# Three norms and the opening of a two-layer decoder kernel: squares moved behind the next unit, weights split early, filler passes on TensorE

## The chip, the cores and the metric

One Trainium2 chip, one of its cores, one launch of one kernel. The metric is the device time of the execution in microseconds (us). TensorE (PE, with its weight loads as PEld), VectorE (DVE), ScalarE (ACT), GpSimd (POOL) and SyncE (SP, which here only issues DMAs) each work through a row of instructions of their own, in program order, and wait for each other on semaphores.

## The reference

A decoder of two layers (an RG-LRU layer, then a sliding-window attention layer) and after it a third block with an mLSTM, a Fourier mixer and 16 experts, on 512 tokens of width 1024, in float32. The change touches the norms of the two layers. Cut to those:

```python
def rms_norm(x, g):
    xf = x.astype(jnp.float32)
    y = xf * lax.rsqrt(jnp.mean(xf * xf, axis=-1, keepdims=True) + EPS)
    return (y * g.astype(jnp.float32)).astype(x.dtype)
...
    for l in range(DEPTH):
        hn = rms_norm(h, norm_mix_pre[l])
        ...
        mixed = jnp.concatenate([y, m_out], axis=-1) @ w_out[l]
        h = h + rms_norm(mixed, norm_mix_post[l])
        f = swiglu_ffn(rms_norm(h, norm_ffn_pre[l]), w_ffn_in[l], w_ffn_out[l])
        h = h + rms_norm(f, norm_ffn_post[l])
        if l == N_A_LAYERS - 1:
            kv = rms_norm(h, norm_kv) @ w_kv_shared
```

So between two matrix products stand two norms one behind the other: that of the product just made (over the 1024 features of each token), the addition to the residual h, and the norm of the sum before the next product.

## The kernel before, in words

**Layout.** Activations lie with features on the 128 partitions and the 512 tokens along the free axis, in 8 chunks `X[:, k, :]`. `bank[0]` to `bank[7]` are the eight PSUM banks of 128x512.

**Three passes.** Each product is made of three fast passes: a float32 operand is split into a high part (a cast to fp32r, by ACT) and a low part (the value less its high part, by DVE), and `three_pass` adds high*high, high*low and low*high. Weights arrive in halves of 128x1024 in `ring[0]` and `ring[1]`; `split_high` and `split_low` split a half into the slot `wh[:, s]`, `wl[:, s]`. `ring[2]` and `ring[3]` are a second pair; `Early` loads and splits both halves of one unit through them into a buffer of its own.

**Units.** `stream` runs over the units of a matrix; a unit is two halves of 24 passes of 512 columns each. Its argument `fused` is an object whose `first_unit` computes unit 0 together with the norm in front of it, `early` an `Early` that holds unit 1.

**A norm at the seam.** The last unit of the product before (`rows_closing`) finishes chunk by chunk. `rows_root` squares each chunk on ACT, adds the squares on DVE, sums them over the partitions by one-column passes against `ones` (four, one for each 128 tokens), takes root and reciprocal, and `spread_passes` brings the four columns of roots back to all partitions by four passes against the identity, into `bank[0]`. `Transition.first_unit` then runs over the chunks: `scale` and `add` on DVE put the scaled chunk into the residual X, `highs` on ACT and `lows` (ACT and POOL, twice DVE) split X times the next norm's gain, `square` on ACT and `pair` on DVE start the sum of squares of the second norm, `sums` puts four one-column passes on PE after every second chunk. The root of the second norm (`root`, `spread`) is only needed where the products are taken out of their banks (`evacuate`), since it is a factor for each token.

**The places.** There are three such seams: the first mixing product to the first feed-forward (`mix_out` to `ffn(0)`), the first feed-forward to the keys and values of layer two, and the second mixing product to the second feed-forward. `Opening` is what stands at the program's start: it turns the tokens to features by 32 passes against the identity, and then runs chunk by chunk: square, high part, low part, four one-column sums on PE, products of unit 0. `memory_part` is side work between its units.

**What sets the order.** No scheduler: the rows of the engines are written out by hand in program order, as are the waits.

Of the kernel before, what the change touches and what calls it, by code (L numbers as in the profile page):

```python
# [128 lines left out]
def program(nc, I, out):  # L129
# [4 lines left out]
    with top:  # L134
# [62 lines left out]
        slot_split, slot_used = [0, 0], [0, 0]  # L197
# [8 lines left out]
        def load_half(src, i, s):  # L206

            g = loads[0]
            loads[0] += 1
            ap, view = src(i, s)  # L210
            if g >= 2:
                SP.wait_ge(split_done.sem, g - 1)
            load(sp, landed[s], view(ring[s][:, :]), ap)
# [9 lines left out]
        def split_low(s):  # L223

            V.wait_ge(high_done.sem, split_done.n + 1)
            V.tensor_tensor(wl[:, s, :], ring[s][:, :], wh[:, s, :].bitcast(F32),  # L226
                            ALU.subtract).then_inc(split_done.sem, 1)
# [13 lines left out]
        class Early:  # L241


            def __init__(self, name, src, unit, at):
                self.src, self.unit = src, unit
# [4 lines left out]
            def load(self, *after):  # L250
                sp.need(*after)
                for s in range(2):
                    ap, view = self.src(self.unit, s)
                    load(sp, landed[2 + s], view(ring[2 + s][:, :]), ap)

            def split(self, s, *after):
                act.need(*after)
                S.wait_ge(landed[2 + s].sem, landed[2 + s].n)
                S.copy(self.high[:, s, :], ring[2 + s][:, :]).then_inc(self.high_line.sem, 1)
                self.high_line.n += 1  # L260
                V.wait_ge(self.high_line.sem, self.high_line.n)
                V.tensor_tensor(self.low[:, s, :], ring[2 + s][:, :], self.high[:, s, :].bitcast(F32),
                                ALU.subtract).then_inc(self.split_line.sem, 1)
                self.split_line.n += 1

# [59 lines left out]
        def stream(units, src, products, evacuate=None, side=None, then=None, fused=None, beside=None, paired=None, early=None, closing=None):  # L325
# [3 lines left out]
            for i in range(units):  # L329
# [5 lines left out]
                for s in range(2):  # L335
                    if s in opened:
                        opened.remove(s)
                    elif fused and i == 1:
                        if s == 0:
# [3 lines left out]
                            fused.root()  # L343
# [14 lines left out]
                    elif early and i == 1:  # L358
                        PE.wait_ge(early.split_line.sem, s + 1)
                        products(i, s, False, early).then_inc(used_done.sem, 1)  # L360
# [7 lines left out]
                    if fused and i == 1:  # L368
                        if s == 0:
                            fused.spread()  # L370
                        else:
                            for both in range(2):
                                if early:
# [52 lines left out]
        def columns_products(n, xh, xl, to=0, ready=None):  # L426


            def products(i, s, first, halves=None):
# [5 lines left out]
                for k in range(KC):  # L435
                    if first and ready:
# [6 lines left out]
        def token_products(tiles, xh, xl, to=0, between=None, early=None):  # L443
# [9 lines left out]
            for m in range(tiles):  # L453
# [5 lines left out]
                if m == 0 and between:  # L459
                    between()  # L460
# [153 lines left out]
        def rows_root(floor=None, next_src=None):  # L614
# [2323 lines left out]
```

## Time and profile before

| | |
|---|---|
| three runs, median (lowest to highest) | 1937.38 us (1934.39 to 1938.14) |
| the profiled execution, its own time | 1939.88 us |
| its span, first to last instruction | 1938.3 us |
| PE busy in it | 1803.8 us, 93% of the span |
| mean granted TensorE clock | 0.950 |

The profile is of one execution. A row of the timeline gives start and duration of an instruction (or of several alike, xN, with the time from the first's start to the last's end), its output and input tiles with their shapes, and in brackets the idle time of its engine just before and what ended it. A one-column pass in float32 counts as two records.

### The profile page before, as it was taken

How to read it: one execution, taken by the hardware profiler on the slowest of the kernel's cores; microseconds unless marked ns; L12 is line 12 of the kernel's file. 1: busy time of each engine (PE TensorE's matmuls, PEld its weight loads, DVE VectorE, ACT ScalarE, POOL GpSimd, SP SyncE). 2: the span in 40 equal slices, each digit the busy share in tenths (PEclk: the TensorE clock that was granted, in tenths of full speed). 3: DMA queues.
4: the chain of work that ended last, by engine and by line, in shares of the span. 5: the costliest groups of instructions: out<-in, count | busy, mean ns of one | idle time of the engine just before them, and what ended most of it. 6: DMA issues, size and time to landing. Idle time of an engine off the chain costs nothing.

```text
span 1938.3 us, 25431 instructions
## 1 busy us (share of the span) xinstructions
PE 1803.8 (93%) x9065; PEld 1491.9 (77%) x9065; DVE 1213.7 (63%) x2169; ACT 904.9 (47%) x1470; POOL 150.7 (8%) x155
## 2 busy tenths in 40 slices
PE   7997999999999996899999999799977979999997
PEld 6775778888887864678888888688566868888885
DVE  3544758887423656456876533653574478889888
ACT  3436443232213545453223222342383368888885
POOL 1000010000000100020110000210000210110102
PEclk7999999999999898999999999799998789999999
DMA  4223315455432125024654343420112269999994
GB/s 144 82 78 118 99 51 141 131 147 146 120 98 88 32 66 207 24 86 119 187 172 141 109 121 96 127 58 11 45 45 66 107 234 387 394 386 369 382 373 182
DMA packets 203853, 289.30 MB, mean 149 GB/s; under 512 B 12332, under 2 KB 150548, under 8 KB 203636
## 3 DMA queue, kind: packets, MB, share of 16 engines
q1 hardware_dynamic: 188788, 239.56, 37.3%
q0 software_dynamic: 11920, 36.48, 6.1%
q10 hardware_dynamic: 3056, 12.06, 1.6%
q8 instruction: 58, 0.95, 0.2%
q14 instruction: 31, 0.25, 0.0%
HBM read 271.77 MB, written 21.53 MB: 151 GB/s over the span
## 4 chain that ended last, share of the span: by engine, by line
PE 82%; DVE 8%; ACT 7%; issue 1%; DMA 1%; ACTq 0%; POOL 0%; another core or an unknown queue 0%; DVEq 0%; POOLq 0%
PE bank L200 23%; PE bank L202 23%; PE bank L201 23%; PE bank L69 10%; PE bank L880 1%; DVE tmp L69 1%; PE bank L2421 1%; DVE weights_low L226 1%; ACT squares L69 1%; PE bank L1877 1%; DVE z_and_u L69 1%; ACT weights_high L220 1%; DVE ring L69 1%; DVE X L69 1%; ACT spare L69 1%
## 5 line engine op out<-in xcount | busy, mean ns | idle before, releaser
L226 DVE TENSOR_TENSOR weights_low<-ring,weights_high 128x1024 fp32r<-128x1024 f32 x194 | 236.9, 1223 | 367.3 <-ACT weights_high L220 367.0
L200 PE MATMUL bank<-XH,weights_high 128*128 128x512 f32 x1008 | 404.5, 401 | 14.3 <-DVE XL L69 5.7
L202 PE MATMUL bank<-XH,weights_low 128*128 128x512 f32 x1008 | 397.8, 395 | 0.0
L201 PE MATMUL bank<-XL,weights_high 128*128 128x512 f32 x1008 | 396.7, 394 | 0.0
L220 ACT CAST weights_high<-ring 128x1024 fp32r<-128x1024 f32 x194 | 202.8, 1048 | 384.8 <-PE bank L202 384.4
L200 PEld LDWEIGHTS bank<-XH,weights_high 128*128 128x128 f32 x1008 | 192.2, 191 | 56.9 <-issue 8.1
L202 PEld LDWEIGHTS bank<-XH,weights_low 128*128 128x128 f32 x1008 | 191.8, 190 | 41.4
L201 PEld LDWEIGHTS bank<-XL,weights_high 128*128 128x128 f32 x1008 | 192.5, 191 | 39.0 <-issue 0.5
L2461 DVE TENSOR_TENSOR XL<-ring,XH 128x1024 fp32r<-128x1024 f32 x144 | 169.7, 1218 | 12.1 <-ACT XH L2455 12.1
L2455 ACT CAST XH<-ring 128x1024 fp32r<-128x1024 f32 x144 | 145.2, 1049 | 0.5 <-PE bank L202 0.3
L69 DVE SCALAR_TENSOR_TENSOR squares<-ring,c_silu,squares 128x128 f32<-128x128 f32 x384 | 135.2, 352 | 13.6
L200 PE MATMUL bank<-hidden_high,weights_high 128*128 128x512 f32 x352 | 137.3, 390 | 0.9 <-DVE weights_low L226 0.9
L202 PE MATMUL bank<-hidden_high,weights_low 128*128 128x512 f32 x352 | 137.0, 389 | 0.0
L201 PE MATMUL bank<-hidden_low,weights_high 128*128 128x512 f32 x352 | 137.0, 389 | 0.0
L189 POOL DMA_DIRECT2D ring<-in_w_ada x48 | 42.5, 887 | 628.1 <-DVE squares L298 393.7
L2461 DVE TENSOR_TENSOR weights_low<-ring,weights_high 128x1024 fp32r<-128x1024 f32 x72 | 86.0, 1216 | 0.0
L200 PEld LDWEIGHTS bank<-hidden_high,weights_high 128*128 128x128 f32 x352 | 66.1, 188 | 15.2 <-issue 1.5
L202 PEld LDWEIGHTS bank<-hidden_high,weights_low 128*128 128x128 f32 x352 | 66.1, 188 | 13.7
L201 PEld LDWEIGHTS bank<-hidden_low,weights_high 128*128 128x128 f32 x352 | 66.1, 188 | 13.6
L1389 ACT ACTIVATE tmp<-tmp 128x512 f32<-128x512 f32 x44 | 27.8, 632 | 102.3 <-DVE tmp L1385 102.3
L200 PE MATMUL bank<-weights_high,gathered_high 128*128 128x256 f32 (+1 forms) x216 | 70.9, 328 | 3.6 <-DVE weights_low L2461 1.8
L2455 ACT CAST weights_high<-ring 128x1024 fp32r<-128x1024 f32 x72 | 74.0, 1053 | 0.0
(541 smaller groups left out, 3364.2 us busy)
## 6 DMA issues: line engine op xcount, KB each, us to landing
ring<-in_w_ffn_in SPq DMA_DIRECT2D x88, 512.0 KB, 4.8
ring<-in_w_gate SPq DMA_DIRECT2D x72, 512.0 KB, 5.5
ring<-in_w_up SPq DMA_DIRECT2D x72, 512.0 KB, 7.3
ring<-in_w_down SPq DMA_DIRECT2D x72, 512.0 KB, 5.9
ring<-in_w_ada POOLq DMA_DIRECT2D x48, 512.0 KB, 4.7
ring<-in_w_ffn_out SPq DMA_DIRECT2D x44, 512.0 KB, 3.5
ring<-in_w_out SPq DMA_DIRECT2D x24, 512.0 KB, 3.5
slot_output<-expert_out SPq DMA_DIRECT2D x18, 512.0 KB, 6.8
```

Source lines behind the costliest of these rows:

```text
L69: op(*args, **kw).then_inc(self.line.sem, 1)
L189: queue.eng.dma_start(dst, src).then_inc(ln.sem, 16)
L200: PE.matmul(out_ap, w_h, x_h, start=first, stop=False, skip_group_check=True)
L201: PE.matmul(out_ap, w_h, x_l, start=False, stop=False, skip_group_check=True)
L202: return PE.matmul(out_ap, w_l, x_h, start=False, stop=last, skip_group_check=True)
L220: S.copy(wh[:, s, :], ring[s][:, :]).then_inc(high_done.sem, 1)
L226: V.tensor_tensor(wl[:, s, :], ring[s][:, :], wh[:, s, :].bitcast(F32), ALU.subtract).then_inc(split_done.sem, 1)
L880: return PE.matmul(bank[s][:, cols], w[:, s, k * P:(k + 1) * P], x[:, k, cols], start=start, stop=stop, skip_group_check=True)
L1389: S.activation(sg, sg, ACT.Silu).then_inc(silu_done.sem, 1)
L1877: return PE.matmul(bank[s][:, :], w[:, s, k * P:(k + 1) * P], x[:, k, :], start=k == 0 and w is wh and x is XH, stop=k == KC - 1 and x is ...
L2455: S.copy(high[s], raw[q]).then_inc(l_high.sem, 1)
L2461: V.tensor_tensor(low[s], raw[q], high[s].bitcast(F32), ALU.subtract).then_inc(l_split.sem, 1)
```

## The change

1. **rows_root**: the square of the last chunk and its addition go in two halves of 256 tokens, and one group of four one-column sums replaces two. Where `first` is given, unit 0 of the next matrix is loaded and split here into a buffer of its own, high parts on ACT, low parts on POOL; chunks 1 and 2 are copied out of their banks (`aside`); `hold(n)` puts n filler passes, identity times identity into `bank[2]`, on PE; the spread goes into two banks, half a bank each. Where only `next_src` is given (behind the second feed-forward), the split of the next weights moves behind the reciprocal and its low parts to POOL.
2. **Transition**: the first unit holds no squares, pairs and sums any more. `squares` stands behind it (ACT squares, DVE adds), `root` puts its four sums on PE behind the first half of unit 1, `spread` into the middle of the second half. Unit 2's weights are split ahead of unit 1. Behind the first feed-forward, `root` and `spread` go behind the second and the third tile of the values.
3. **Opening**: squares leave PE's row; POOL adds them, DVE the last three, and four sums stand behind unit 0. Weights of both slots are split before chunk 2 is copied, unit 1's weights are loaded and split early, and the loads of the memory and of the gate weights go behind them.

The diff, cut to its core:

```diff
+        def hold(n):
+            for _ in range(n):
+                PE.matmul(bank[2][:, 0:P], ident, ident, start=True, stop=True, skip_group_check=True)
...
         def rows_root(...):
+            if first:
+                first.load()
+                first.split(0, *first.free)
-            for c in range(KC):
+            for c in range(last):
...
+                if c == 3 and first:
+                    bank_free[1] = [act.do(S.copy, aside[1], bank[1][:, :])]
+                    bank_free[2] = [vec.do(V.tensor_copy, aside[2], bank[2][:, :], after=[squared[2]])]
+                if c == 4 and first:
+                    first.split(1, *first.free)
+            for cols in halves:
+                t = act.do(S.activation, squares[last % 4][:, cols], bank[last][:, cols], ACT.Square, after=[added[last - 4]])
+                summed.append(vec.do(V.tensor_tensor, total[:, cols], total[:, cols], squares[last % 4][:, cols], ALU.add,
+                                     after=[t, added[last - 1]]))
+            if first:
+                pe.need(*bank_free[1], *bank_free[2])
+                hold(4)
+            for t in range(TT):
+                PE.wait_ge(vec.line.sem, summed[2 * t // TT][1])
...
+            if first:
+                hold(3)
...
         class Transition(Residual):
-                square(0)
+                hold(6)
...
+                PE.wait_ge(self.first.split_line.sem, 2)
...
+                hold(3)
                 for k in range(1, KC):
...
-                    square(k)
-                    if k in (3, 5, 7):
-                        pair(k - 3)
...
-                    if k in (3, 5, 7):
-                        sums(k - 3)
+                self.squares(low)
+            def root(self):
+                pe.need(self.all_squares, *bank_free[2])
+                for t in range(TT):
+                    self.summed = pe.do(PE.matmul, bank[2][:, t:t + 1], tmp[:, 0, t * P:(t + 1) * P], ones[:, 0:1],
+                                        start=t == 0, stop=t == TT - 1, skip_group_check=True)
+                super().root()
...
         class Opening(Residual):
-                    sum_tokens(k)
-                    if k >= 3:
-                        products(k - 3)
+                products(0, 0)
+                products(1, 0)
+                for k in range(KC):
+                    if k > 1:
+                        done = products(k, 0)
+                    done = products(k, 1)
+                pe.need(*bank_free[2], all_squares)
...
-        load(act, mem_landed, memin, I["mem"][0].rearrange("(t p) d -> p t d", p=P))
+        opening_early = Early("opening", x_src, 1, 210560)
+        opening_early.load()
+        load(sp, mem_landed, memin, I["mem"][0].rearrange("(t p) d -> p t d", p=P))
...
+        def between_values(m):
+            if m == 1:
+                residual.root()
+                split_queries(range(4, KC))
+            if m == 2:
+                residual.spread()
```

PE's row in the opening, the rows from the one that turns the gains to columns (`conv_x`) on. Before (`squares` and `spare` hold the squares of a chunk):

```order
L69 MATMUL bank<-const_tables,conv_x 128x128
L69 MATMUL bank<-ones,squares 128x1 x8
L69 MATMUL bank<-ones,spare 128x1 x4
L69 MATMUL bank<-ones,squares 128x1 x4
L200 MATMUL bank<-XH,weights_high 128x512
L201 MATMUL bank<-XL,weights_high 128x512
L202 MATMUL bank<-XH,weights_low 128x512
L200 MATMUL bank<-XH,weights_high 128x512
L201 MATMUL bank<-XL,weights_high 128x512
L202 MATMUL bank<-XH,weights_low 128x512
L69 MATMUL bank<-ones,squares 128x1 x4
```

The row goes on with six products and four sums in turn for five chunks; then products only. In the changed kernel 48 products stand directly behind that first row, and at their end, ahead of unit 1 from its own buffer:

```order
L202 MATMUL bank<-XH,weights_low 128x512
L69 MATMUL bank<-ones,tmp 128x1 x4
L200 MATMUL bank<-XH,opening_unit_high 128x512
L201 MATMUL bank<-XL,opening_unit_high 128x512
L202 MATMUL bank<-XH,opening_unit_low 128x512
```

Eight groups of four sums became one, and it moved from ahead of the products to behind unit 0.

PE's row at the first seam, from the end of the mixing product to chunk 0 of the feed-forward. Before:

```order
L69 MATMUL bank<-ones,tmp 128x1 x4
L69 MATMUL bank<-ones,spare 128x1 x4
L69 MATMUL bank<-const_tables,roots 128x128 x4
L880 MATMUL bank<-XH,weights_high 128x256
L880 MATMUL bank<-XH,weights_low 128x256
```

And in the changed kernel (L277 is `hold`):

```order
L277 MATMUL bank<-const_tables 128x128 x4
L69 MATMUL bank<-ones,tmp 128x1 x4
L277 MATMUL bank<-const_tables 128x128 x3
L69 MATMUL bank<-const_tables,roots 128x128 x4
L277 MATMUL bank<-const_tables 128x128 x6
L913 MATMUL bank<-XH,first_ffn_unit_high 128x256
L913 MATMUL bank<-XH,first_ffn_unit_low 128x256
```

One group of sums went, thirteen filler passes came (three more stand behind chunk 0), and the products read `first_ffn_unit` in place of the slot.

POOL's row from the gate weights to the first seam, the lines of before with -, those of the changed kernel with + (`ISA` is a reload of POOL's library):

```order
 L189 DMA w_gate_r<-in_w_gate_r 128x6x128
 L189 DMA w_gate_i<-in_w_gate_i 128x6x128
+L69 ISA
+L69 TENSOR_TENSOR tmp<-squares 128x512
+L69 TENSOR_TENSOR tmp<-tmp,spare 128x512 x2
+L69 TENSOR_TENSOR tmp<-tmp 128x512
 L189 DMA const_tables<-in_constants 128x3684
-L189 DMA ring<-in_w_ada 128x8x128 x2
-L69 ISA
-L69 TENSOR_TENSOR XL<-spare,XH 128x512
+L267 TENSOR_TENSOR first_ffn_unit_low<-ring,first_ffn_unit_high 128x1024 x2
 L189 DMA ring<-in_w_ada 128x8x128 x2
```

Four additions and the reload moved into the opening, and two subtractions of 128x1024 stand ahead of the loads of `in_w_ada`.

## Rows read from the trace of the kernel before

**Rows 1.** The page, parts 1 and 2: busy time and granted clock in 40 slices.

```profile
PE 1803.8 (93%) x9065; PEld 1491.9 (77%) x9065; DVE 1213.7 (63%) x2169; ACT 904.9 (47%) x1470; POOL 150.7 (8%) x155
PEclk7999999999999898999999999799998789999999
```

**Rows 2.** Timeline, PE in the opening (start, us, instruction, idle before and its end).

```profile
20.12 0.77 PE L200 MATMUL bank<-XH,weights_high 128*128 128x512 f32 x1
...
22.83 1.70 PE L69 MATMUL bank<-ones,squares 128*128 128x1 f32 x8
...
44.78 0.50 PE L200 MATMUL bank<-XH,weights_high 128*128 128x512 f32 x1 [2.45 <-DVE weights_low L226]
...
49.68 0.40 PE L202 MATMUL bank<-XH,weights_low 128*128 128x512 f32 x1
...
51.99 1.05 PE L69 MATMUL bank<-const_tables,roots 128*128 128x128 f32 x8
```

**Rows 3.** Windows: stretch, busy us (instructions) by engine, then clock, DMA share, GB/s.

```profile
20.00:36.00 16.00, 16.00 (x53) 13.68 (x53) 4.58 (x7) 3.75 (x7) 0.00 (x0) 0.50 0.13 35
52.00:55.00 3.00, 2.76 (x25) 2.52 (x24) 0.52 (x1) 1.23 (x3) 0.00 (x0) 1.00 0.00 0
```

**Rows 4.** Timeline, ACT and DVE in the opening.

```profile
12.42 0.63 ACT L69 ACTIVATE squares<-X 128x512 f32<-128x512 f32 x1 [7.59 <-DVE columns L69]
12.96 0.71 ACT L69 ACTIVATE XH<-X,columns 128x512 fp32r<-128x512 f32 x1
...
14.70 1.03 ACT L220 CAST weights_high<-ring 128x1024 fp32r<-128x1024 f32 x1
...
15.77 1.23 DVE L226 TENSOR_TENSOR weights_low<-ring,weights_high 128x1024 fp32r<-128x1024 f32 x1
...
42.42 1.99 ACT L220 CAST weights_high<-ring 128x1024 fp32r<-128x1024 f32 x2 [16.55 <-PE bank L202]
```

**Rows 5.** Timeline at the first seam, PE, ACT and DVE.

```profile
238.21 0.39 PE L202 MATMUL bank<-XH,weights_low 128*128 128x512 f32 x1
...
238.97 0.59 ACT L69 ACTIVATE spare<-bank 128x512 f32<-128x512 f32 x1
...
241.66 0.27 ACT L69 ACTIVATE roots<-bank,epsilon 128x4 f32<-128x4 f32 x1 [1.17 <-PE bank L69]
...
242.28 2.04 PE L69 MATMUL bank<-const_tables,roots 128*128 128x128 f32 x8 [0.66 <-DVE roots L69]
...
245.15 0.89 DVE L69 TENSOR_TENSOR X<-X,tmp 128x256 f32<-128x256 f32 x2
...
246.79 0.55 PE L880 MATMUL bank<-XH,weights_high 128*128 128x256 f32 x1 [2.47 <-DVE tmp L69]
```

**Rows 6.** Windows at the seams: the first seam's gap, then all three whole.

```profile
238.60:246.80 8.20, 4.34 (x25) 4.05 (x25) 5.38 (x9) 3.81 (x8) 0.00 (x0) 0.63 0.44 128
238.60:276.70 38.10, 33.70 (x165) 28.20 (x166) 19.75 (x32) 20.67 (x34) 8.29 (x6) 0.87 0.13 36
624.30:664.70 40.40, 36.33 (x216) 32.39 (x215) 27.40 (x43) 25.13 (x43) 8.84 (x7) 0.83 0.16 47
847.00:885.30 38.30, 34.48 (x165) 28.46 (x165) 19.23 (x32) 20.70 (x34) 8.26 (x6) 0.87 0.12 35
```

**Rows 7.** Timeline, DVE and PE in the first seam's unit 0, PE at unit 1.

```profile
253.08 0.75 DVE L69 SCALAR_TENSOR_TENSOR bank<-bank,columns,rstd 128x512 f32<-128x512 f32 x1
253.74 0.67 DVE L69 TENSOR_TENSOR X<-X,bank 128x512 f32<-128x512 f32 x1
...
253.99 0.95 PE L69 MATMUL bank<-ones,squares 128*128 128x1 f32 x8
...
264.75 0.48 PE L200 MATMUL bank<-XH,first_ffn_unit_high 128*128 128x512 f32 x1
...
270.32 1.05 PE L69 MATMUL bank<-const_tables,roots 128*128 128x128 f32 x8
```

**Rows 8.** Timeline, POOL in the first seam's unit 0.

```profile
247.27 1.82 POOL L69 TENSOR_TENSOR XL<-spare,XH 128x512 fp32r<-128x512 f32 x1 [12.90 <-ACT spare L69]
```

More of the change, by code:

```diff
@@ L426, in columns_products, with products @@
         def columns_products(n, xh, xl, to=0, ready=None):
-            def products(i, s, first, halves=None):
+            def products(i, s, first, halves=None, between=None):
                 high, low = (halves.high, halves.low) if halves else (wh, wl)
@@ L435, in products @@
                 for k in range(KC):
+                    if between and k == KC // 2:
+                        between()
                     if first and ready:
@@ L661, in rows_root @@
             if next_src:
-                split_low(1)
+                for s in range(2):
+                    split_high(s)
+                    split_low(s, G)
                 opened.update((0, 1))
-            return spread_passes(0, 0, t)
+            if not first:
+                return spread_passes(0, 0, t)
+            pe.need(*bank_free[0], t)
+            spread = []
+            for t in range(TT):
+                b = 2 * t // TT
+                spread.append(pe.do(PE.matmul, bank[b][:, t * P:(t + 1) * P], roots[:, 0, t:t + 1].broadcast_to([P, P]), ident,
+                                    start=True, stop=True))
+            return spread[1::2]
         class Residual:
+            roots_late = False
             def __init__(self, gain, spread, next_gain=None, keep_floor=False, router=None):
@@ L881, in one_pass @@
                                      skip_group_check=True)
-                def sums(k):
-                    PE.wait_ge(vec.line.sem, paired[k][1])
-                    pe.need(*bank_free[2])
-                    for t in range(TT):
-                        summed[k] = pe.do(PE.matmul, bank[2][:, t:t + 1], sq[:, k // 2 % 2, t * P:(t + 1) * P], ones[:, 0:1],
-                                          start=k + t == 0, stop=k == last - 1, skip_group_check=True)
-                scale(0)
-                rstd_copied = act.do(S.copy, rstd_t[:, :], bank[0][:, :], after=[scaled[0]])
-                bank_free[0] = [rstd_copied]
-                high_of = []
-                for cols in halves:
+                w_h, w_l = self.first.high, self.first.low
+                hold(6)
+                high_of = []
+                for h, cols in enumerate(halves):
+                    scaled[0] = vec.do(V.scalar_tensor_tensor, moved[0][:, cols], kept[:, cols], self.gain[:, 0:1],
+                                       bank[h][:, cols], ALU.mult, ALU.mult, after=[self.spread_done[h]])
+                    rstd_copied = act.do(S.copy, rstd_t[:, cols], bank[h][:, cols], after=[scaled[0]])
+                    bank_free[h] = [rstd_copied]
                     add(0, cols)
@@ L999, in first_unit @@
-                    if k in (1, 2):
-                        split_high(k - 1)
-                        split_low(k - 1)
-                    sum_tokens(k)
-                    if k >= 3:
-                        products(k - 3)
-                for k in range(KC - 3, KC):
-                    products(k)
-                self.summed = summed[KC - 1]
+                self.early.split(0)
+                for k in (5, 6, 7):
+                    square(k)
+                t = vec.do(V.tensor_tensor, last_three, last_three, squares[6 % 5], ALU.add, after=[squared[5], squared[6]])
@@ L1241, in memory_part @@
             if (i, s) == (2, 0):
+                act.need(used_done.now())
                 slots = (sq[:, 0, :], sq[:, 1, :], tmp[:, 0, :], tmp[:, 1, :])
```

296 lines of the change are left out of this document (159 added, 137 removed).

## The prediction

> **What bounds the kernel now.** I read the page's first two parts first [rows 1]: PE is busy for 93% of the span, so the time is nearly PE's row, and a gain must come from passes that leave that row, from gaps in it, or from passes that run at the lower of TensorE's two clock levels (1.2 and 2.4 GHz). The clock line shows the last: it is low in the first slice, and dips again where the norms stand. So I read those places, PE's timeline first, then the engine that ended each wait.
>
> In the opening the first product starts at 20.12 us, and six products and one group of four sums take turns [rows 2]. Six products fill 20.12 to 22.83, 0.45 us each, and the group takes 1.70. The window from 20 to 36 shows PE busy throughout (16.00 of 16.00 us) at a granted clock of 0.50, the 1.2 GHz level [rows 3]. A row full of such a mixture did not raise the clock. After unit 0 ACT casts unit 1's weights, having waited 16.55 us on PE [rows 4], and PE then waits 2.45 us for the low parts; unit 1 starts at 44.78 and the clock is up only at 49.68, 4.9 us later, where a product shows 0.40 [rows 2]. Its first half ends at 51.99.
>
> At the first seam the closing product ends at 238.60 and the next product starts at 246.79 [rows 5]. In this gap of 8.2 us the granted clock averages 0.63, and over the whole seam 0.87; the other two seams have 0.83 and 0.87 [rows 6]. Its chain is ACT's last square (0.59), DVE's addition, PE's sums, ACT's root (at 241.66), DVE's reciprocal, PE's spread (2.04, against 1.05 for the same eight records in [rows 7]), then DVE; the first product was released by the scaling that frees a bank ("tmp"), after 2.47 idle us [rows 5]. Unit 0 then runs from 246.79 to 264.75, 17.96 us. Yet the 24 products between 264.75 and 270.32 take 5.57, so 0.232 each, and 48 need 11.1 [rows 7].
>
> **The opening.** ACT takes the first high part where it squared before: 12.42 plus 0.71; behind it and the next high part the cast of 1.03 ends at about 14.2, and DVE's low half (1.23) at about 15.4, instead of 17.0 [rows 4]. The first product can start there. I let it run 4.9 us at the low level, as unit 1 did [rows 2]: 11 products of 0.45. The other 37 at 0.232 take 8.6, so unit 0 ends at 28.9. DVE has, after 15.4, six copies and seven low parts (0.75 each, taken from the like form in [rows 7]), two lows of 1.23 and three additions (0.68): 14.3 us, so the sum of squares is ready at 29.7. One group of sums (0.95) brings unit 1 to 30.8, and its first half (5.57) to 36.4, where 51.99 stood: **−15.6 us**. If the clock stayed low through all of unit 0 and its sums, that would be 15.4 + 21.6 + 1.7 + 5.6 = 44.3, −7.7; without any wait for the sums, 35.4, −16.6. The squares of the seven other chunks (ACT, 0.63 each) and their additions are covered by the products. The side work that moves behind (memory, gate weights) keeps its size; the loads were far ahead of their use, and I price the move at nothing. If that cover is gone, part of the gain returns (a rival).
>
> **The first seam.** The last square in halves: 0.43 each (between 0.27 for four columns and 0.59 for 512, [rows 5]), starting at 238.97 as now; the second half's addition (0.45) ends at about 240.2; sums of the last two token groups at the full clock (0.48) at 240.7; root and reciprocal, 0.62 from 241.66 to 242.28, at 241.3; half a spread (0.53) at 241.85. Scaling and adding half a chunk (0.9) and its high part (about 0.48) give a first product at 243.3 to 243.6. I take 243.5: −3.3. The copies of chunks 1 and 2 take away the wait for "tmp". This rests on the full clock in the gap, which the thirteen filler passes have to keep; at 52 to 55 us 25 passes of that shape (spread and turning by the identity) ran at 1.00 [rows 3]. Each filler costs about 0.11 (2.76 by 25), and they stand where PE would wait.
>
> Unit 0 next. Squares, pairs and four groups of sums leave it. What then limits it? PE needs 6 x 0.232 = 1.39 a chunk, DVE a scaling and an addition, 1.26 from 253.08 to the end of the addition at 254.41 less their overlap [rows 7]; PE stays the longer. So 11.1, 0.3 for three fillers, and 1.3 for the first chunks' arrival: 12.7 instead of 17.96, −5.2. The squares that moved behind (eight on ACT, additions on DVE, some 5 us each) end during unit 1's first half, before the four sums behind it, which cost 0.95. Together −3.3 − 5.2 + 0.9 = **−7.6**, bounds −5 (the first product at 245.0, unit 0 at 13.8) and −9 (DVE hidden altogether).
>
> The weights' low parts go from DVE to POOL. Neither trace row has POOL at 128x1024; the nearest is 1.82 for half of that [rows 8], so at most 3.6 a half. POOL idles 12.90 us before that row. The second half is cast behind the fourth chunk, some four chunks of 1.39 before 238.6, so at about 233 to 236; its low part ends by 238 to 241, ahead of 243.5: nothing on the path. The cover is 2.5 us or more. For this I weigh the Trainium skill, "GPSIMD Engine Reference", section 3.1: a two-input elementwise operation on that engine takes 1.96 times VectorE's time. By that factor and DVE's 1.23 [rows 4] it would be 2.4, an estimate; it too would end ahead of the product. The same page's section 4.1 would have such work on VectorE, which speaks against the change only where POOL's end is waited for.
>
> **The other places.** The third seam holds the same pieces and 38.30 us [rows 6]: **−7.6**. The seam to the values holds them too, in 40.40; but there root and spread come behind the second and third tile of the values, and the scaling by the root, which the queries' input needs, then ends later than the faster products: I allow 0.6 (between 0 and 3), **−7.0**. Behind the second feed-forward one group of sums goes (0.95) and the low parts go to POOL ahead of its additions: **−0.5**, between −2 and +2.
>
> **Sum.** −15.6 − 7.6 − 7.0 − 7.6 − 0.5 = −38.3. The span of 1938.3 becomes 1900.0; the execution's own time, 1939.88, becomes 1901.6. It lies 2.5 above the median of the runs, so the median becomes **1899 us**; with the bounds nearer the middle of each term 1893 to 1906.
>
> **Rivals.**
> 1. POOL is late in the opening. The reload of its library moves from the idle time before the first subtraction [rows 8] to ahead of its four additions. All that is known is that it fitted into 12.90 us. If it takes all that from 15.4 on, POOL adds from 28.3 (four at 1.82) to 35.6, DVE's three end at 37.6, and unit 1 starts at 38.5 instead of 30.8: +7.7, **1907**. For it: the additions are short but the reload is not seen. Against: it can run before the first square is there.
> The Trainium skill, "GPSIMD Engine Reference", section 1.1, says that libraries are fetched by DMA at run time; no row here shows how long.
> 2. The fillers don't hold the clock. Then the spread remains at 2.04 and the sums at 1.70, the first product comes near 246.1 and some low products follow: about +5 at each of three seams, **1914**. For it: PE was full from 20 to 36 us and still at 0.50 [rows 3], there with one-column sums. Against: full clock through identity passes at 52 to 55 [rows 3].
> By the Trainium skill, "TensorE: Matmul & The Clock Gate", Part 4, passes in transpose mode don't bring the full clock; the fillers are ordinary products, and the stretch from 52 to 55 kept it.
> 3. Half of the opening's gain is given back, since memory, gate weights or their loads, now later, are waited for: +7.8, **1907**. For it: those loads are issued behind unit 1's. Against: nothing in the trace waits for them now.
> 4. Slower: POOL's subtractions of 128x1024 hold up unit 0 at every seam. To eat 38.3 us each of three seams would have to lose 12.8, so a low half ends at 256 instead of 241: about 20 us for one. The nearest row's 3.6 speaks against it; DVE and POOL working at once, which rows of before hardly show, speaks for some stretch of it. At twice that, 40 us, it is **1960**.
>
> **How the numbers follow.** The forecast gets 0.62, rival 1 0.17, rival 2 0.10, rival 3 0.08, rival 4 0.03. The range from 1890 to 1911 takes in rivals 1 and 3 and the bounds of the terms, and leaves out rivals 2 and 4 and some of the tails. About 0.2% (3.9 us) is what a measurement of this kernel can tell from no change. The first three rivals all end well below 1933, so faster has 0.95, same 0.02 (rival 4 with 13 us a seam), slower 0.03.
>
> **What the next profile would show.** Right: PE's opening row dense from about 15.5 on, the clock up near 20, unit 1 near 31, the first half's end near 36; the seams at 30.5, 33.4 and 30.7 instead of 38.10, 40.40 and 38.30 [rows 6]; granted clock near 1.00 in the gap; no sums between a chunk's products. Wrong: an idle time before the opening's four sums that ends on POOL or DVE (rival 1); a spread of 2 us and a clock below 0.7 in the gap (rival 2); new idle times of PE on memory or gates (3); PE's first chunk released by POOL (4).

## The result, and the profile after

The changed kernel takes 1914.89 us (median of 4 runs, 1910.86 to 1921.14) against 1935.89 beside it: a ratio of 0.9901, 95% interval 0.988 to 0.9923, some 19 us less by the ratio. 1899 was forecast, 1890 to 1911 given: half of the gain came, and the range missed it. The profiled execution, the longest of the four, took 1921.14 us, with a span of 1919.7.

The page's parts 1 and 2 of the changed kernel, to be held against [rows 1]:

```profile
PE 1784.9 (93%) x8993; PEld 1476.6 (77%) x8993; DVE 1234.6 (64%) x2186; ACT 911.4 (47%) x1484; POOL 178.8 (9%) x170
PEclk9898999999999998899999999699998789999999
```

Of the clock's digits the first rose from 7 to 9 (the opening) and the 14th from 8 to 9 (the second seam). The second, the fourth, the 17th (the attention of layer two, which the change doesn't touch) and the 26th (the norm behind the second feed-forward) fell by one. First the opening on PE's timeline:

```profile
16.37 0.77 PE L200 MATMUL bank<-XH,weights_high 128*128 128x512 f32 x1 [3.40 <-DVE weights_low L226]
...
21.50 0.40 PE L200 MATMUL bank<-XH,weights_high 128*128 128x512 f32 x1
...
31.23 1.05 PE L69 MATMUL bank<-ones,tmp 128*128 128x1 f32 x8 [1.36 <-DVE tmp L69]
32.15 0.48 PE L200 MATMUL bank<-XH,opening_unit_high 128*128 128x512 f32 x1
...
37.70 1.05 PE L69 MATMUL bank<-const_tables,roots 128*128 128x128 f32 x8
```

As forecast to 1.5 us: products from 16.4 (15.4 was forecast), the full clock 5.1 us later, unit 1 at 32.15 (30.8), its first half done at 37.7 (36.4), where [rows 2] had 51.99. These 14.3 us are still there at the first seam (the last closing product starts at 223.73 instead of 238.21). There the forecast fails. PE, DVE and POOL from the closing to unit 1:

```profile
223.96 1.05 PE L277 MATMUL bank<-const_tables 128*128 128x128 f32 x8
227.45 1.05 PE L69 MATMUL bank<-ones,tmp 128*128 128x1 f32 x8 [2.44 <-DVE tmp L69]
...
229.16 1.68 PE L69 MATMUL bank<-const_tables,roots 128*128 128x128 f32 x8
230.63 2.62 PE L277 MATMUL bank<-const_tables 128*128 128x128 f32 x12
233.01 0.36 PE L913 MATMUL bank<-XH,first_ffn_unit_high 128*128 128x256 f32 x1
...
237.50 0.50 PE L913 MATMUL bank<-XH,first_ffn_unit_high 128*128 128x512 f32 x1 [1.23 <-ACT XH L69]
...
246.27 0.39 PE L200 MATMUL bank<-XH,first_ffn_unit_high 128*128 128x512 f32 x1
```

```profile
222.74 3.33 DVE L69 TENSOR_TENSOR tmp<-tmp,squares 128x512 f32<-128x512 f32 x2
...
233.19 1.79 DVE L69 SCALAR_TENSOR_TENSOR first_ffn_chunk<-first_ffn_chunk,columns,rstd 128x512 f32<-128x512 f32 x1
...
235.57 1.12 DVE L69 TENSOR_TENSOR X<-X,first_ffn_chunk 128x512 f32<-128x512 f32 x1
...
238.53 0.67 DVE L69 TENSOR_TENSOR X<-X,bank 128x512 f32<-128x512 f32 x1
```

```profile
222.33 2.39 POOL L267 TENSOR_TENSOR first_ffn_unit_low<-ring,first_ffn_unit_high 128x1024 fp32r<-128x1024 f32 x1 [2.25 <-ACT first_ffn_unit_high L263]
...
233.06 1.38 POOL L69 TENSOR_TENSOR XL<-spare,XH 128x512 fp32r<-128x512 f32 x1 [6.59 <-ACT spare L69]
234.72 1.42 POOL L69 TENSOR_TENSOR XL<-squares,XH 128x512 fp32r<-128x512 f32 x1 [0.29 <-ACT squares L69]
238.14 1.31 POOL L69 TENSOR_TENSOR XL<-squares,XH 128x512 fp32r<-128x512 f32 x1 [2.00 <-ACT squares L69]
```

Read DVE against POOL. POOL's subtraction ends at 224.72; DVE's two additions, 1.48 where nothing runs beside them (`late_low` below), take 3.33. POOL's next two end at 234.44 and 236.14; DVE's scaling (0.75 elsewhere) ends at 234.98 and its addition at 236.69, 0.54 and 0.55 behind POOL's ends. In all three DVE's inputs lie in SBUF. But the addition at 238.53 runs beside a POOL subtraction in 0.67: one of its inputs lies in PSUM (`bank`). So **a DVE instruction whose inputs both lie in SBUF waits until POOL's running instruction has ended**. PE pays in two places: 2.44 us ahead of the sums, and 1.23 for chunk 2. The Trainium skill, "SBUF — State Buffer", section "Who interferes with whom", has this rule: a VectorE instruction with two SBUF inputs contends with a GpSimd one that reads SBUF, because its second input comes through a read interface that the two share; one with at most one SBUF input does not contend, outside of the two-port modes. The trace agrees in all these pairs.

The opening shows the same, which the forecast had not reckoned with either. DVE and POOL there:

```profile
20.44 0.74 DVE L69 SCALAR_TENSOR_TENSOR XL<-X,columns,XH 128x512 fp32r<-128x512 f32 x1
...
21.70 1.18 DVE L69 SCALAR_TENSOR_TENSOR XL<-X,columns,XH 128x512 fp32r<-128x512 f32 x1
...
23.41 1.18 DVE L69 SCALAR_TENSOR_TENSOR XL<-X,columns,XH 128x512 fp32r<-128x512 f32 x1
...
25.11 2.88 DVE L69 SCALAR_TENSOR_TENSOR XL<-X,columns,XH 128x512 fp32r<-128x512 f32 x2
```

```profile
20.69 1.65 POOL L69 TENSOR_TENSOR tmp<-squares 128x512 f32<-128x512 f32 x1 [1.00 <-ACT squares L69]
22.48 3.27 POOL L69 TENSOR_TENSOR tmp<-tmp,spare 128x512 f32<-128x512 f32 x2
25.89 1.56 POOL L69 TENSOR_TENSOR tmp<-tmp 128x512 f32<-128x512 f32 x1
```

Beside POOL's four additions DVE's low parts take 1.18, 1.18 and 2.88 (two), where one alone takes 0.74. The first ends at 22.88, 0.54 behind POOL's 22.34, the last at 27.99, 0.54 behind 27.45. Together DVE loses some 2.4 us, and PE's 1.36 ahead of the opening's sums are a wait for DVE.

The three seams whole, as in [rows 6]:

```profile
224.10:259.00 34.90, 31.23 (x165) 26.92 (x164) 25.02 (x37) 20.32 (x35) 11.51 (x10) 0.95 0.26 76
606.70:642.50 35.80, 31.89 (x216) 28.18 (x214) 29.87 (x47) 25.32 (x47) 9.63 (x8) 1.00 0.05 16
831.50:865.20 33.70, 30.21 (x165) 25.48 (x164) 24.01 (x36) 20.32 (x35) 11.15 (x10) 1.00 0.27 79
```

The clock is nearly full, yet against [rows 6] the seams give 3.2, 4.6 and 4.6 us, not 7.6, 7.0 and 7.6. Behind the second feed-forward the same wait stands, DVE and POOL:

```profile
1216.92 2.04 DVE L69 TENSOR_TENSOR X<-X,tmp 128x512 f32<-128x512 f32 x1
...
1213.31 5.11 POOL L226 TENSOR_TENSOR weights_low<-ring,weights_high 128x1024 fp32r<-128x1024 f32 x2 [155.56 <-ACT weights_high L220]
```

From the last closing product to the first product of z and u it takes 28.54 us there (1209.41 to 1237.95); before, 26.29 (1229.59 to 1255.88).

### The profile page after: what moved, and what is told of

Same layout as the page of the kernel before. It is cut to its first block, busy times and chain, and to the rows that moved or that the text cites. A ratio compares the mean times of both kernels' runs of the same rounds, so it can differ in the third digit from the quotient of the medians.

```text
span 1919.7 us, 25360 instructions
## 1 busy us (share of the span) xinstructions
PE 1784.9 (93%) x8993; PEld 1476.6 (77%) x8993; DVE 1234.6 (64%) x2186; ACT 911.4 (47%) x1484; POOL 178.8 (9%) x170
## 4 chain that ended last, share of the span: by engine, by line
PE 82%; DVE 10%; ACT 6%; issue 1%; DMA 1%; POOL 0%; DVEq 0%; ACTq 0%; POOLq 0%
PE bank L200 23%; PE bank L202 22%; PE bank L201 22%; PE bank L69 10%; DVE tmp L69 2%; PE bank L913 1%; DVE X L69 1%; PE bank L2496 1%; DVE weights_low L226 1%; PE bank L1952 1%; DVE z_and_u L69 1%; ACT squares L69 1%; DVE ring L69 1%; DVE XL L69 1%; PE bank L2845 1%
## 5 line engine op out<-in xcount | busy, mean ns | idle before, releaser
L226 DVE TENSOR_TENSOR weights_low<-ring,weights_high 128x1024 fp32r<-128x1024 f32 x184 | 224.6, 1223 | 332.1 <-ACT weights_high L220 331.7
L200 PE MATMUL bank<-XH,weights_high 128*128 128x512 f32 x992 | 396.4, 400 | 15.3 <-DVE XL L69 5.7
L202 PE MATMUL bank<-XH,weights_low 128*128 128x512 f32 x992 | 390.3, 393 | 0.0
L201 PE MATMUL bank<-XL,weights_high 128*128 128x512 f32 x992 | 389.7, 393 | 0.0
L220 ACT CAST weights_high<-ring 128x1024 fp32r<-128x1024 f32 x186 | 194.1, 1048 | 370.6 <-PE bank L202 370.0
L2536 DVE TENSOR_TENSOR weights_low<-ring,weights_high 128x1024 fp32r<-128x1024 f32 x72 | 86.0, 1216 | 0.0
L2530 ACT CAST weights_high<-ring 128x1024 fp32r<-128x1024 f32 x72 | 74.3, 1054 | 0.8 <-PE bank L202 0.8
```

What stands on the lines that cost most here:

```text
L200: PE.matmul(out_ap, w_h, x_h, start=first, stop=False, skip_group_check=True)
L201: PE.matmul(out_ap, w_h, x_l, start=False, stop=False, skip_group_check=True)
L202: return PE.matmul(out_ap, w_l, x_h, start=False, stop=last, skip_group_check=True)
L220: S.copy(wh[:, s, :], ring[s][:, :]).then_inc(high_done.sem, 1)
L226: eng.tensor_tensor(wl[:, s, :], ring[s][:, :], wh[:, s, :].bitcast(F32), ALU.subtract).then_inc(split_done.sem, 1)
L2530: S.copy(high[s], raw[q]).then_inc(l_high.sem, 1)
```

## The experiments

In all of them the number of expert blocks is masked after its load (`last_block & 31`). "Gap" is the time from the moment when the pass behind the closing's last product can start (223.96 in the profile after) to the first product of the next matrix. Counted from the end of that last product (224.12), as in the prediction, it is 0.16 less.

**The changed kernel again** (`again`; no other edit).

> The changed kernel once more (as in all kernels here, the number of expert blocks is masked with a constant right after its load, one register operation). The profile after showed the attention of layer two, which the change doesn't touch, 5 to 7 us longer than before, at a granted clock of 0.75 where it had 0.94. Theory C (a lower clock there in some executions): the stretch from the products of 743.5 to the first product of the mixing (42.6 us after, 37.4 before) comes out nearer to 37 in this execution, and the time lies between 1910 and 1916. Theory D (the change itself costs it): again 42 to 43, and 1917 to 1922. The seams are as in the profile after in either case (the three gaps from the closing's last product to the first product of the next matrix 9.0, 6.5 and 6.8 us).

Measured: 1914.41 us, ratio 0.9899 (0.9877 to 0.992); the profiled execution 1922.08. Its attention took 49.2 us, between the two theories; opening, seams and the norm behind the second feed-forward repeat within 0.9, 0.3 and 0.1 us. So the changed places are steady here, and an untouched one is not. The attention of layer two in the profile after, and in the run `late_low_c2` (below):

```profile
734.90:786.10 51.20, 38.00 (x353) 31.17 (x353) 30.30 (x127) 35.99 (x117) 0.00 (x0) 0.83 0.01 1
```

```profile
730.40:776.40 46.00, 32.64 (x352) 26.19 (x352) 30.80 (x128) 35.48 (x117) 0.00 (x0) 0.96 0.01 2
```

DVE and ACT do the same; PE is busy 5.4 us longer, at a granted clock of 0.83 instead of 0.96.

**Low parts on DVE** (`lows_dve`), at all three seams, of which the first is shown:

```diff
-        first = Early("first_ffn_0", ffn_src(0), 0, 208000, 0, pool)
+        first = Early("first_ffn_0", ffn_src(0), 0, 208000, 0)
```

> At the three seams the low parts of the next matrix's unit 0 go to DVE, where POOL made them. Theory A (a DVE instruction with both inputs in SBUF waits until POOL's running instruction has ended; so additions of 0.69 took 2.3 to 3.5 at the end of the closing, and the sums came late): DVE's additions come back to 0.7 each though DVE has 2.4 us more to do, PE's waits ahead of the sums fall from 2.44, 1.01 and 1.42 us to 0.9 at most, the gaps from 9.0, 6.5 and 6.8 to 5.5 to 6.5, and the time is 3 to 6 us below that of the run with nothing changed. Theory B (the lower clock in the gap is what eats the gain, whatever POOL does): the same within 1.5 us. Rival (DVE is the fuller engine, and the low parts hold up the squares there): 1 to 3 us slower.

The gaps became 6.4, 5.5 and 7.1 us, the third longer than before the edit. DVE's additions are back at 0.69 and the waits ahead of the sums 1.05 at the first seam, so theory A holds there; at the third, DVE's own low part (1.22) stands ahead of the last additions and PE waits 1.77: the rival's share. The time, 1918.16 (1909.25 to 1920.06), ratio 0.9914 (0.9892 to 0.9936), doesn't tell it from the changed kernel, so the 3 to 6 us expected of theory A did not show in it.

**No fillers** (`nohold`): `for _ in range(0)` in `hold`.

> All filler passes are left out, all else as in the changed kernel. If the fillers keep the clock at the second and third seam (the spread took 1.13 us there, half of the 2.05 of before), the spreads come back to 2.05, the first products run at the lower level, and it is 4 to 8 us slower than the run with nothing changed. If they do nothing, or cost what they give (each 0.11 us ahead of waiting work), the same within 1.5 us.

1922.74 us, ratio 0.9945 (0.9926 to 0.9963): 8 us slower than `again`. PE at the first seam:

```profile
228.80 1.84 PE L69 MATMUL bank<-ones,tmp 128*128 128x1 f32 x8 [3.41 <-DVE tmp L69]
231.30 2.04 PE L69 MATMUL bank<-const_tables,roots 128*128 128x128 f32 x8 [0.66 <-DVE roots L69]
234.37 0.55 PE L913 MATMUL bank<-XH,first_ffn_unit_high 128*128 128x256 f32 x1 [1.02 <-ACT rstd L69]
```

Sums and spread are at the lower level again, so the fillers do hold the clock in this kernel. At the first gap they gave nothing all the same (9.0 there, 9.1 here). In the profile after, the six behind the spread ran mostly at the lower level, until 233.0. The first product, which in `nohold` starts 0.10 behind ACT's copy of the roots, started there 1.25 behind it (the copy ended at 231.76). What they gave shows behind the gap, in unit 0: a granted clock of 1.00 where `nohold` has 0.87. But the three seams together are only 2.3 us longer than in the profile after; the other 5 to 6 us of the median I could not place.

**Chunk 2 stays in its bank** (`c2_nohold`), without fillers, which need that bank:

```diff
-                    bank_free[2] = [vec.do(V.tensor_copy, aside[2], bank[2][:, :], after=[squared[2]])]
...
-                moved = {0: tmp[:, 0, :], 1: tmp[:, 1, :], 2: self.aside[2], **{k: bank[k][:, :] for k in range(3, KC)}}
+                moved = {0: tmp[:, 0, :], 1: tmp[:, 1, :], **{k: bank[k][:, :] for k in range(2, KC)}}
```

> As the run without fillers, and chunk 2 stays in its bank: no copy of it in the closing, and its scaling and addition have an input in PSUM. Theory A: the scaling of 1.76 and the addition of 1.11 (beside POOL's low parts of chunks 0 and 1) come back to 0.75 and 0.67, PE's wait of 1.2 to 1.7 us for chunk 2 goes, and it is 3 to 5 us faster than the run without fillers. Theory B (no such waiting, the wait of PE has another cause): the same within 1.5 us.

Unit 0 went from 14.35, 14.36 and 14.33 us (`nohold`) to 13.27, 13.91 and 13.02: theory A's sign, with 1.1, 0.4 and 1.3 us where 1.2 to 1.7 were expected. The time, 1920.94, ratio 0.9935 (0.9916 to 0.9954), is not told from `nohold`; the 3 to 5 us expected of it did not show.

**Second low part late, and the old split behind the second feed-forward** (`late_low`; low parts on DVE):

```diff
-                    first.split(1, *first.free)
+                    first.split(1, *first.free, low=False)
...
+            if first:
+                first.split(1, *first.free, high=False)
...
             pe.need(m0, squared[0])
```

> The changed kernel with three parts undone or moved: low parts of unit 0's weights on DVE, the second behind the additions of the last squares (ahead of the reciprocal, where DVE waits anyway), and behind the second feed-forward the weights' split on ACT and DVE between the squares as before. Theory A (waits of DVE for POOL): the first seam's gap from the last closing product to the first next one goes from 9.0 to 9.3 us to about 5.5, the second and third from 6.7 to 5.3, and the stretch behind the second feed-forward (closing to the first product of z and u) from 28.5 to 26; together 7 to 9 us below the changed kernel: 1904 to 1909. Theory B (only the clock matters): gaps within 0.5 us of those of the run with the low parts on DVE (6.6, 5.7, 7.3), 1911 to 1916.

DVE and PE at the first seam:

```profile
223.35 1.48 DVE L69 TENSOR_TENSOR tmp<-tmp,squares 128x512 f32<-128x512 f32 x2
...
226.41 1.22 DVE L275 TENSOR_TENSOR first_ffn_unit_low<-ring,first_ffn_unit_high 128x1024 fp32r<-128x1024 f32 x1
```

```profile
226.21 1.05 PE L69 MATMUL bank<-ones,tmp 128*128 128x1 f32 x8
...
227.92 1.13 PE L69 MATMUL bank<-const_tables,roots 128*128 128x128 f32 x8
...
230.48 0.36 PE L926 MATMUL bank<-XH,first_ffn_unit_high 128*128 128x256 f32 x1
```

The additions take 1.48 instead of 3.33, the wait ahead of the sums is gone, the spread is at full clock, and the gap fell from 9.0 to 5.4 us; the second became 5.7 and the third 6.3. The seams take 32.4, 35.0 and 33.2 us, 3.8 less in all. The part behind the second feed-forward is a miss: 28.3 us, not 26. DVE's addition is back at 0.69, but the casts now stand ahead of the last square's halves, and PE waits 1.97 us for the sums. The time, 1915.26, ratio 0.9902 (0.9878 to 0.9927), is that of the changed kernel: the gaps came out as theory A had them, the time where theory B had put it.

**And chunk 2 in its bank** (`late_low_c2`): the fillers ahead of the spread write into bank 1, the nine behind it go.

> As the run before it, and chunk 2 stays in its bank: its copy goes, the fillers ahead of the spread write into bank 1, the nine fillers behind the spread are left out. Theory A: DVE's scaling (1.76) and addition (1.11) of chunk 2 come back to 0.75 and 0.67 beside POOL's low parts, unit 0 takes 13.0 instead of 14.3 us, 1 to 1.5 us less at each of three seams: 1900 to 1906. If the nine fillers behind the spread were what kept the clock: unit 0 starts at the lower level, 1 to 3 us more at each seam, and the time is 1908 to 1915.

1911.09 us, ratio 0.9885 (0.986 to 0.991), the fastest by its median; the seams take 30.9, 35.4 and 32.0 us, 6.1 less than in the profile after. POOL and DVE in the first seam's unit 0:

```profile
231.49 1.35 POOL L69 TENSOR_TENSOR XL<-spare,XH 128x512 fp32r<-128x512 f32 x1 [10.59 <-ACT spare L69]
```

```profile
231.62 1.41 DVE L69 SCALAR_TENSOR_TENSOR bank<-bank,columns,rstd 128x512 f32<-128x512 f32 x2
232.94 0.68 DVE L69 TENSOR_TENSOR X<-X,bank 128x512 f32<-128x512 f32 x1
```

No wait is left: 0.7 each, with the same POOL work beside it. Unit 0 takes 12.9, 14.7 and 13.9 us; without the nine fillers the clock fell at the second and third seam (0.90 and 0.95 over the seam). Against `late_low` the medians give 4.2 us, within the 3 to 4.5 expected, but the seams only 2.3, and the intervals of the two times overlap. The time is above theory A's range, as `late_low`'s was, and in the one given for nine fillers that are missed.

**Fillers of the second seam alone out** (`hold13`: a flag in `hold`; `best`: the same in `late_low_c2`).

> The changed kernel with the fillers of the second seam (behind the first feed-forward) left out, those of the first and third kept. So far the four profiles in which the second seam ran at the full clock have an attention of layer two of 51.2, 49.2, 46.6 and 51.1 us (from its first products with the values to the next mixing product), the five in which the clock fell there 46.0 each. Theory E (where the fillers hold the clock at the second seam, the lower level comes later, in the attention, and costs there as much or more): the clock falls at the second seam, that seam becomes 0 to 1.5 us longer, the attention takes 46.0, the mixing product behind it 43.4 instead of 45.0, and the executions lie between 1908 and 1914 instead of 1911 to 1922. Rival (chance of the execution): attention anywhere from 46 to 51, and times as without the edit.

> The run with the second low part late and chunk 2 in its bank, with the seven fillers of the second seam left out too (those ahead of the spread at the first and third stay). By theory E the attention is at 46.0 and the time 1906 to 1911, at or below that run's 1911.1. If fillers there were worth their place: 1911 to 1914.

1922.95 us (0.9939, 0.9923 to 0.9955) and 1915.79 (0.9911, 0.9895 to 0.9927). In `hold13` the clock fell at the second seam and the attention still took 51.1 us: theory E is refuted, by this one profile. From the closing to the queries the second seam became 0.9 us longer in the one and 1.2 shorter in the other; why the times are 8 and 5 us longer stays open.

**The opening alone** (`opening_only`, then `opening_again`, `opening_3` and `opening_4`: the same kernel), and **the kernel before** again (`before_again`, `before_3`, `before_4`). The edit is the new class, its loads and

```diff
-               then=opener(mem_keys_src), beside=memory_part)
+               then=opener(mem_keys_src), beside=memory_part, early=opening_early)
```

> The kernel before with the new opening alone (its class, its loads, unit 1 split early); the seams as before. Opening's own gain by the profile after: the first half of unit 1 ends at 37.7 instead of 52.0, 14.3 us. If it stays in the total, the time is 13 to 16 us below before (ratio 0.992 to 0.993). If an earlier start shifts later stretches into a lower clock (the attention of layer two lost 5 us of it in the profile after), 8 to 11 us below, and the attention from its first products with the values (757.2) to the next mixing product (803.2) takes 49 to 51 us instead of 46.0. With the seams' parts then worth 38.3 - 15.6 predicted, and 20 - 14 = 6 measured.

> The kernel before once more, for a second profile: its executions fall in two groups, 1930 to 1934 and 1937 to 1943, and the profile read for the prediction (1939.88) is of the second. If this execution is of the first, the stretch that is 5 to 8 us shorter is where the comparison of the two profiles misled: by theory the tail behind the third mixing product (406.6 us) or the mixer at 1500 to 1560, where the lost clock was 20.5 us; the seams stay 38.5, 40.7 and 38.7.

> The new opening alone once more, for a second profile: its executions go from 1923.4 to 1930.2, the profile had 1924.3 with every stretch behind the opening as in the profile of before. If this execution lies near 1929, the stretch that is 5 us longer is named by comparing the two; the opening itself again ends its first half of unit 1 at 37 to 38.6.

`opening_only` gave 1928.08 (median of 12) against 1932.61, ratio 0.9967 (0.9952 to 0.9982): 4.5 us by the medians and 6.4 by the ratio, where its trace shows 14 less. The attention took 46.0 us, so it isn't lost there. That is less than either forecast. The repeats were both long, 1940.42 and 1929.87. Against `opening_only`, `opening_again` is longer in several places (2.1 us between the opening and the first seam, 2.4 between the second and the third, 1.1 in the third), so no single stretch tells.

> The kernel before, a third profile. Both profiles so far (1939.88, 1940.42) lie in the slower third of its executions (1929 to 1943, median 1933). If this one lies near 1931, the stretch behind the first seam that is 5 to 9 us shorter is where most executions of the kernel before are faster than its profile, and where the opening's 13 us seem to be lost; candidates by the spread seen in other kernels: the tail behind the third mixing product (403 to 411 us) and the mixer and its norm (1230 to 1525, 269.3 us). If it lies near 1940 again, it remains open.

> As the run ahead of it: a fourth profile of the kernel before, with the same question and the same candidates.

> The new opening alone, a third profile. Its executions go from 1923 to 1930 with a median of 1928; the profiles so far have 1924.3 and 1929.9, and from the closing of the first mixing product on the same length as the kernel before (1699 and 1703 us against 1700 and 1702). If this one lies near 1928, its stretches from there on say what a usual execution has.

> As the run ahead of it: a fourth profile of the new opening alone.

1939.18, 1931.95, 1920.86 and 1925.22 us. `before_4` is by its time the usual execution. Of the 7.9 us that part it from the profile read for the prediction neither candidate named ahead holds any; 6.5 lie in the opening. Its window from 20 to 36 us, as in [rows 3], and where the spread stands:

```profile
20.00:36.00 16.00, 16.00 (x81) 13.89 (x81) 5.38 (x9) 4.55 (x8) 0.00 (x0) 0.86 0.17 49
```

```profile
45.48 0.72 PE L69 MATMUL bank<-const_tables,roots 128*128 128x128 f32 x5
```

The same row of sums and products, but the clock is at 0.86 in that window and not 0.50, 81 instructions pass instead of 53, and the spread starts at 45.5. The other three profiles of the kernel before have 52.0, 49.8 and 50.5; the four of the opening alone 37.5, 37.1, 37.0 and 36.6. The seams of `before_4`, whole:

```profile
233.80:273.50 39.70, 35.30 (x165) 29.31 (x166) 19.74 (x32) 20.66 (x34) 8.28 (x6) 0.83 0.12 35
621.10:658.80 37.70, 33.63 (x216) 29.79 (x215) 27.43 (x43) 24.99 (x43) 8.84 (x7) 0.91 0.13 39
840.50:877.00 36.50, 32.67 (x166) 27.01 (x166) 19.28 (x32) 20.68 (x34) 8.29 (x6) 0.91 0.13 39
```

The same instructions as in [rows 6], but 2.9 us less in all: the seams' clock and length, too, are those of one execution. At the second seam the spread took 2.05 us in the profile read for the prediction and 1.13 to 1.17 in the other three, without any filler. The three long executions are 1939 to 1940 us, and of 43 others of that kernel 30 lie below 1936. That most of those have an opening like `before_4`'s is inferred from their times; they have no profile.

## Why the prediction was wrong, by its steps

- **The opening, −15.6.** The step that failed is the old length, "A row full of such a mixture did not raise the clock". The new length was nearly right (37.7 for 36.4); DVE's sum of squares was ready at 31.2 and not 29.7: its row began 0.9 later and it lost 2.4 to POOL, of which prices set too high gave part back. The old length is not, by its times, what the kernel usually takes. And the sentence is wrong already in the profile read; the window to 36 us stops just short of the rise:

```profile
31.36 1.70 PE L69 MATMUL bank<-ones,squares 128*128 128x1 f32 x8
...
35.63 1.09 PE L69 MATMUL bank<-ones,squares 128*128 128x1 f32 x8
...
36.91 0.40 PE L201 MATMUL bank<-XL,weights_high 128*128 128x512 f32 x1
```

  The clock rose during the last sums of that row, and in `before_4` some 12 us earlier, in the same row. Unit 1 is misread too: its products begin at the full clock (0.39 at 45.11), fall to 0.63 at 46.35 and are back at 49.68, so 4.9 us was not the length of a low stretch. That the new opening ran low for 5.1 us, near that figure, is luck. In the other three profiles unit 1 does not fall at all. Against `before_4` the opening is worth 8 us, against the profile read 14; the timed runs of the opening alone say 4.5 to 6.4. This is a mis-sized term, by 6 us or more.
- **The gaps, −3.3 each.** The step that failed is "its low part ends by 238 to 241, ahead of 243.5: nothing on the path". POOL did end in time, but while it ran DVE's additions, with both inputs in SBUF, stood still. It took 2.39 to 2.81 us an instruction; the 2.4 estimated by the factor of the Trainium skill, "GPSIMD Engine Reference", section 3.1, is at the lower end. The first gap became 0.7 longer, not 3.3 shorter: the sums came 2.1 us later than forecast, and behind that wait the clock fell, so that the spread took 1.68 and the fillers held the first product up. The second became 1.4 shorter, the third 0.3 longer; that third gap was 6.3 us in the profile read, its spread already at the full clock (1.13), and had less to give than the first. `late_low` shows it: with POOL out of the way the gap, by the prediction's count, is 5.3, where 4.9 was forecast.
- **Unit 0, −5.2 each.** 13.26, 14.35 and 14.37 us, where 12.7 was forecast. The DVE waits for POOL were missing in "PE stays the longer"; without them, and without fillers in unit 0 (`late_low_c2`), it takes 12.9 at the first seam. The three fillers, priced at 0.3, cost 0.6: the 25 passes of the stretch from 52 to 55 us are records of 0.11, and a filler pass makes two of them. The trace of before had the wait already, unread, behind the row of [rows 8]:

```profile
249.40 1.29 POOL L69 TENSOR_TENSOR XL<-tmp,XH 128x512 fp32r<-128x512 f32 x1 [0.30 <-ACT tmp L69]
```

```profile
250.38 0.86 DVE L69 TENSOR_TENSOR squares<-squares,spare 128x512 f32<-128x512 f32 x1
```

  The addition ends at 251.24, 0.55 behind POOL's end, after 0.86 us instead of 0.69.
- **Sums behind unit 1, +0.95; the wait for the queries, 0.6.** Right: 0.95 and 0.82.
- **Behind the second feed-forward, −0.5.** +2.3, just outside its bounds, by the same wait. In the profile after, an addition loses 1.35 and the spread, at the lower level, takes 2.05 for 1.13. But the spread is not the cause: in `nohold` it took 1.13 and the stretch still 28.5 us, because DVE then waited for POOL the longer (two additions of 1.61 and 2.06).
- **The rivals.** POOL was not late in the opening: it added from 20.69 to 27.45, and PE waited 1.36 for DVE, whose low parts POOL's additions had held up. The fillers held the clock at the second and third seam (1.00 over the whole seam), and after the wait of 2.44 not quite at the first. Memory and gates cost nothing that shows: from the start of the opening's spread to the end of the first closing it is 186.4 us, before 186.6. POOL's low parts did cost, but through DVE and at a few microseconds (6.1 less over the three seams in `late_low_c2`).

The sum of what the traces show depends on the execution of before that it is held against. Against the profile read it is −14.3 (opening) − 12.4 (seams) + 2.3, so −24; against `before_4` −7.8 − 9.5 + 2.3, so −15. Measured was −19, between the two, so the sum does not settle how the gain divides. By time the opening alone gives 4.5 to 6.4, which leaves some 13 for the rest. The waits for POOL and the opening's two speeds were each shown in traces; that the waits cost time was not, since `late_low` is no faster than the changed kernel, and `late_low_c2`, the one run ahead of it, is 3 to 4 us faster by medians, with intervals that overlap. Open are these differences between traces and times, and where the fillers' other 5 to 6 us come from.

## What to carry to other kernels

Work that is moved to POOL is not free because POOL idles: look which DVE instructions with both inputs in SBUF will run beside it, and leave one input in PSUM where that can be. Filler passes cost time where PE would not wait: at the lower clock six of them held up a product here by 1.2 us. Before a term is priced from a stretch at the lower clock, see in several executions that the stretch always has that clock: a profile is one execution, and here some 6 us of the term were that one's own.

## What was not expected of the hardware

The granted clock of unchanged stretches differs between executions of one program: 0.50, 0.59, 0.50 and 0.86 in the window from 20 to 36 us of the opening in the four profiles of before; and the attention of layer two, which no run edits, took 45.9 to 51.2 us. A DVE instruction held up by POOL ended 0.54 to 0.56 us behind POOL's end. Fillers that shorten three seams by 2.3 us in the traces shorten the time by 8.
